# Hybrid decoder block: the second norm turned by DMA in every tile, and the first gate products in column quarters

## The edit

- The scratch tensor, its stores and the reads from it are gone. All tiles read chunks 16 to 20 as float32.
- In the first tile too the second norm's blocks are turned by DMA; TensorE's 64 turns and the eight evictions behind them are gone.
- In every tile chunk 18, the third of the FFN, is asked for only when the fourth block of the second norm is turned.
- The g weights (chunks 0 and 1) lie in memory as two column halves each. In the first tile these four quarters are four loads that start at once, all eight blocks of x are asked for without a wait, and TensorE takes turns and 256-column products in a fixed list. The silu goes to a float32 area in `mem`, and VectorE multiplies by the gain afterwards.
- In the first tile all q products come before all k products. The decay part of the constants is loaded later.

```diff
-
-
-KEPT = range(16, 21)
...
+FIRST = (("T", 0), (0, 0), ("T", 1), (0, 1), (1, 0), ("T", 2), (1, 1), (0, 2), (1, 2), ("T", 3), (2, 0), (2, 1), (0, 3),
+         ("T", 4), (1, 3), (2, 2), (0, 4), ("T", 5), (1, 4), (2, 3), (0, 5), ("T", 6), (1, 5), (2, 4), (0, 6), ("T", 7),
+         (2, 5), (1, 6), (0, 7), (2, 6), (1, 7), (2, 7), (3, 0), (3, 1), (3, 2), (3, 3), (3, 4), (3, 5), (3, 6), (3, 7))
+SQUARE_AT = {(0, 1): 3, (0, 2): 4, (2, 0): 5, (0, 3): 6, (0, 4): 7}
+
+
+def rotation(s, j, tb):
+
+    return 2 * NTB * s + (NTB * j + tb if s == 0 else 2 * tb + j)
...
+        if s == 0:
+            for j, tb in FIRST:
+                if j == "T":
+                    n1(0, tb)
+                else:
+                    big("first", j, tb)
             for tb in range(NTB):
-                if s == 0 and i == 0:
-                    n1(0, tb)
-                big("g", s, i, tb)
-        for tb in range(NTB):
-            big("q", s, tb)
-            big("k", s, tb)
+                big("q", s, tb)
+            for tb in range(NTB):
+                big("k", s, tb)
+        else:
+            for i in range(2):
+                for tb in range(NTB):
+                    big("g", s, i, tb)
+            for tb in range(NTB):
+                big("q", s, tb)
+                big("k", s, tb)
         n = 0
         for tb in range(NTB):
...
-            if s == 0 and tb >= 2:
-                little("n2", s, tb - 2)
...
-                        if s == 0 and u == 0 and half == 0 and n in (0, 2):
-                            little("n2", s, 6 + n // 2)
...
-    kept_d = nc.dram_tensor("kept", [len(KEPT), 128, 4096], BF16, kind="Internal").ap()
...
+            if s == 0 and c < 2:
+                return ("first", 2 * c + 1, 7)
...
             for tb in range(NTB):
-                if tb == 2:
-                    sp.wait_ge(l_ring[0], 16)
                 sp.dma_start(out=xr[tb], in_=x_block(0, tb)).then_inc(l_x0[tb], 16)
                 if tb == 0:
                     sp.dma_start(out=ident[:], in_=id_d).then_inc(l_id, 16)
-                    sp.dma_start(out=cf[:], in_=cf_d).then_inc(l_cf, 16)
+                    sp.dma_start(out=cf[:, 0:116], in_=cf_d[:, 0:116]).then_inc(l_cf, 16)
             load_row(0)
             load_angles(0)
             sp.wait_ge(l_ring[3], 16)
+            sp.dma_start(out=cf[:, 116:628], in_=cf_d[:, 116:628]).then_inc(l_dec, 16)
...
-                for tb in range(NTB):
-                    transpose_q(s, tb)
-                    transpose_k(s, tb)
+                if s == 0:
+                    for tb in range(NTB):
+                        transpose_q(s, tb)
+                    for tb in range(NTB):
+                        transpose_k(s, tb)
+                else:
+                    for tb in range(NTB):
+                        transpose_q(s, tb)
+                        transpose_k(s, tb)
...
-                if s > 0:
-                    for tb in range(NTB):
-                        transpose_norm2(s, tb)
+                for tb in range(NTB):
+                    transpose_norm2(s, tb)
...
-                pe.wait_ge(l_ring[p % NRING], 16 * (p // NRING + 1))
+                pe.wait_ge(l_ring[p % NRING], 16 * (p // NRING + (p % NRING > 1)))
...
+            def first_product(j, tb):
+                i, half = divmod(j, 2)
+                w = ring[i][:, :].rearrange("p (h k c) -> p h k c", h=2, k=8)[:, half]
+                pb = claim("first", j, tb)
+                if tb == 0:
+                    pe.wait_ge(l_first[j], 16)
+                pe.wait_ge(*free("n1", 0, tb))
+                gemm(pb[:, 0:256], [(hT[:, kc, tb * 128:(tb + 1) * 128], w[:, kc, :]) for kc in range(8)], full("first", j, tb)[0])
+
+            def gate_product(w, s, i, tb):
+                pb = claim("g", s, i, tb)
+                gemm(pb[:].rearrange("p (h c) -> p h c", h=2), [(hT[:, kc, tb * 128:(tb + 1) * 128], w[:, :, kc, :]) for kc in range(8)],
+                     full("g", s, i, tb)[0])
...
+                if s == 0:
+                    for j, tb in FIRST:
+                        if j == "T":
+                            norm1T(0, tb)
+                        else:
+                            first_product(j, tb)
+                else:
+                    for i in range(2):
+                        weights(s, C_G + i)
+                        w = ring[(s * NCH + i) % NRING][:, :].rearrange("p (h k c) -> p h k c", h=2, k=8)
+                        for tb in range(NTB):
+                            if i == 0:
+                                pe.wait_ge(t_n1[tb], 16 * s)
+                            gate_product(w, s, i, tb)
+                wq = weights(s, C_Q)
+                if s > 0:
+                    wk = weights(s, C_K)
                 if s == 0:
                     pe.wait_ge(s_init, 4)
-                for tb in range(NTB):
-                    rows(wq, tb, "q", s, tb)
-                    rows(wk, tb, "k", s, tb)
+                if s == 0:
+                    for tb in range(NTB):
+                        rows(wq, tb, "q", s, tb)
+                    wk = weights(s, C_K)
+                    for tb in range(NTB):
+                        rows(wk, tb, "k", s, tb)
+                else:
+                    for tb in range(NTB):
+                        rows(wq, tb, "q", s, tb)
+                        rows(wk, tb, "k", s, tb)
...
-                    if s == 0 and tb >= 2:
-                        norm2T(s, tb - 2)
...
                                 for tb in range(4 * half, 4 * half + 4):
-                                    if s == 0:
-                                        pe.wait_ge(*free("n2", s, tb))
-                                    else:
-                                        pe.wait_ge(t_n2[tb], 16 * s)
+                                    pe.wait_ge(t_n2[tb], 16 * (s + 1))
                             for n in range(8):
                                 cols(w[n // 4], n % 4, h2T, half, "up", s, u, half, n)
-                                if s == 0 and u == 0 and half == 0 and n in (0, 2):
-                                    norm2T(s, 6 + n // 2)
...
-                if tb >= 2 and s == 0:
-                    act.wait_ge(*full("n1", 0, tb - 2))
-                elif tb >= 2:
+                if tb >= 2 and s > 0:
                     act.wait_ge(t_n1[tb - 2], 16 * s)
-                act.activation(out=xn[tb % 2], in_=x_src(s, tb), func=AF.Square, accum_out=ssq[0][:, tb:tb + 1]).then_inc(s_sq1, 1)
+                elif tb >= 4:
+                    act.wait_ge(s_sq1, tb - 3)
+                squares = pbf[:, tb % 4, :] if s == 0 else xn[tb % 2]
+                act.activation(out=squares, in_=x_src(s, tb), func=AF.Square, accum_out=ssq[0][:, tb:tb + 1]).then_inc(s_sq1, 1)
...
-                    for tb in range(4):
+                    for tb in range(3):
                         norm1_a(0, tb)
-                for i in range(2):
-                    for tb in range(NTB):
-                        n = 16 * s + 8 * i + tb
-                        if s == 0 and i == 0 and 1 <= tb <= 4:
-                            norm1_a(0, tb + 3)
-                        if n >= 4:
+                    for j, tb in FIRST:
+                        if j == "T":
+                            continue
+                        act.wait_ge(*full("first", j, tb))
+                        act.activation(out=silu0[:, tb, j * 256:(j + 1) * 256], in_=bank("first", j, tb)[:, 0:256],
+                                       func=AF.Silu).then_inc(free("first", j, tb)[0], 1)
+                        if (j, tb) in SQUARE_AT:
+                            norm1_a(0, SQUARE_AT[j, tb])
+                else:
+                    for i in range(2):
+                        for tb in range(NTB):
+                            n = 16 * s + 8 * i + tb
                             act.wait_ge(s_sg, n - 3)
-                        act.wait_ge(*full("g", s, i, tb))
-                        act.activation(out=scr[:, (tb % 4) * 512:(tb % 4 + 1) * 512], in_=bank("g", s, i, tb)[:],
-                                       func=AF.Silu).then_inc(free("g", s, i, tb)[0], 1)
+                            act.wait_ge(*full("g", s, i, tb))
+                            act.activation(out=scr[:, (tb % 4) * 512:(tb % 4 + 1) * 512], in_=bank("g", s, i, tb)[:],
+                                           func=AF.Silu).then_inc(free("g", s, i, tb)[0], 1)
                 if s == 0:
                     act.wait_ge(l_cf, 16)
                     act.wait_ge(s_init, 5)
+                    act.wait_ge(s_sg, 16)
                 n = 0
                 for tb in range(NTB):
...
 
             def norm1_evict(s, tb):
 
+                if tb == 0:
+                    dve.wait_ge(l_cf, 16)
                 dve.wait_ge(*full("n1", s, tb))
                 dve.tensor_tensor(out=hT[:, :, tb * 128:(tb + 1) * 128],
                                   in0=bank("n1", s, tb)[:].bitcast(BF16).rearrange("p (k c) -> p k c", k=8),
```

(164 more changed lines are left out.)

3 lines of the change are left out of this document (removed).

## What the kernel has to compute

```python
h = rmsnorm(x, ln_mix)
z = h @ w_in                      # q | k | v | g | pool channels | branch gates
ret = retention_chunkwise(rotary(q) * 128 ** -0.5, rotary(k), v)   # chunks of 128, 4 heads
ret_n = group_norm(ret) * gn_gain
y_ret = (silu(g) * ret_n) @ w_ret_up
y_pool = multiscale_pool(pu, pool_w, pool_scale) @ w_pool_up
gates = sigmoid(gate_logits + b_gate)
x = x + (gates[..., :D] * y_ret + gates[..., D:] * y_pool) @ w_o
h2 = rmsnorm(x, ln_mlp)
x = x + square(relu(h2 @ w_up)) @ w_down          # 1024 -> 4096 -> 1024
return rmsnorm(x, ln_final)                       # x: 4096 rows x 1024 per core
```

## The kernel as it stood

| | before |
|---|---|
| median of 3 runs | 1867.71 us (1867.17 to 1867.97) |
| profiled execution | 1865.33 us, span 1863.8 us |
| TensorE busy | 1833.9 us (98%) |
| VectorE, ScalarE, GpSimd busy | 862.2, 613.9, 603.8 us |
| chain that ended last | TensorE 96%, DMA 2% |
| weight chunks from float32 | 110, median 11.2 us to landing |
| weight chunks from the bf16 scratch | 15, median 7.6 us to landing |

### Profiler output for the unedited kernel

How to read it: one execution, slowest core, us unless ns; L and a number is a source line. 1 busy time by engine, 2 the same in 40 slices (tenths; PEclk the granted TensorE clock), 3 DMA queues, 4 the chain that set the end, 5 groups by cost and what they waited for, 6 DMA issues and landing times.

```text
span 1863.8 us, 26656 instructions; the slowest of 8 cores (1858.1 to 1863.8 us)
## 1 busy us (share of the span) xinstructions
PE 1833.9 (98%) x8840; PEld 855.5 (46%) x8840; DVE 862.2 (46%) x1538; ACT 613.9 (33%) x1112; POOL 603.8 (32%) x738
## 2 busy tenths in 40 slices
PE   5999999999999999999999999999999999999998
PEld 2454444444445544444444554444444454444443
DVE  5536562344653555224454455423365355533225
ACT  3175233122426514222243650312222554131122
POOL 2516423222052642322205454223312355331120
PEclk9999999999999999999999999999999999999999
DMA  8985786776868556547677566746668566653542
GB/s 176 167 129 74 180 148 140 131 135 92 182 105 121 92 147 193 91 67 138 103 169 124 86 94 194 159 69 108 119 136 150 86 82 114 181 113 57 80 69 91
DMA packets 255749, 227.81 MB, mean 122 GB/s; under 512 B 123328, under 2 KB 235968, under 8 KB 254848
## 3 DMA queue, kind: packets, MB, share of 16 engines
q0 software_dynamic: 120096, 139.73, 45.5%
q1 hardware_dynamic: 135520, 86.36, 19.6%
HBM read 288.97 MB, written 23.07 MB: 167 GB/s over the span
## 4 chain that ended last, share of the span: by engine, by line
PE 96%; DMA 2%; DVE 0%; POOL 0%; issue 0%; ACT 0%; DVEq 0%; POOLq 0%; ACTq 0%; SPq 0%
PE ps L424 93%; DMA ring<-wall 2%; PE ps L471 1%; PE ps L472 1%; PE ps L480 1%; PE ps L459 0%; PE ps L430 0%; DMA gx<-x 0%; ACT kx L600 0%; POOL scr L1032 0%; POOL ptmp L1032 0%; DVE mem L779 0%; DVE stat L841 0%; DVE gx L795 0%; POOL stat L1018 0%
## 5 line engine op out<-in xcount | busy, mean ns | idle before, releaser
L424 PE MATMUL ps<-ring,hT 128*128 128x512 bf16 x2048 | 452.2, 381 | 2.9 <-DMA ring<-wall 2.6
L424 PE MATMUL ps<-sgh,ring 128*128 128x512 bf16 x2048 | 444.3, 379 | 0.0
L424 PE MATMUL ps<-ring,mem 128*128 128x512 bf16 x2048 | 444.0, 379 | 0.0
L805 DVE TENSOR_TENSOR gx<-ps,gx 128x512 f32<-128x512 f32 x320 | 219.4, 689 | 221.1 <-PE ps L424 220.9
L424 PEld LDWEIGHTS ps<-ring,hT 128*128 128x128 bf16 x2048 | 200.3, 98 | 242.2 <-issue 9.8
L424 PEld LDWEIGHTS ps<-ring,mem 128*128 128x128 bf16 x2048 | 200.4, 98 | 241.6
L424 PEld LDWEIGHTS ps<-sgh,ring 128*128 128x128 bf16 x2048 | 200.3, 98 | 240.9
L728 ACT ACTIVATE scr<-ps 128x512 f32<-128x512 f32 x256 | 152.8, 597 | 456.2 <-PE ps L424 456.2
L424 PE MATMUL ps<-hT,ring 128*128 128x512 bf16 x1280 | 294.7, 379 | 0.0
L1069 POOL DMA_DIRECT2D ring<-wall x110 | 101.6, 924 | 515.4 <-PE ps L424 485.6
L967 DVE TENSOR_TENSOR mem<-scr 128x512 bf16<-128x512 f32 x128 | 90.6, 708 | 347.4 <-ACT scr L728 347.4
(11 more groups left out here) (94 smaller groups left out, 1340.0 us busy)
## 6 DMA issues: line engine op xcount, KB each, us to landing
ring<-wall POOLq DMA_DIRECT2D x110, 1024.0 KB, 11.2
gx<-x SPq DMA_DIRECT2D x40, 512.0 KB, 6.4
out<-gx SPq DMA_DIRECT2D x31, 512.0 KB, 3.1
ring<-kept POOLq DMA_DIRECT2D x15, 1024.0 KB, 7.6
vzx<-x SPq DMA_DIRECT2D x24, 512.0 KB, 6.8
kept<-ring POOLq DMA_DIRECT2D x5, 1024.0 KB, 5.2
ring<-wpf POOLq DMA_DIRECT2D x3, 1024.0 KB, 7.0
cst<-ang SPq DMA_DIRECT2D x4, 512.0 KB, 10.6
```

The lines of the kernel that those rows point to most:

```text
L424: ins = pe.matmul(out, lhsT=lhsT, rhs=rhs, start=i == 0, stop=i == len(pairs) - 1)
L805: dve.tensor_tensor(out=x_, in0=bank(*name)[:], in1=x_, op=ALU.add).then_inc(free(*name)[0], 1)
```

## Expected

TensorE was taken to bound the kernel, waiting some 22 us, nearly all in the first 45 us. Sum: 1867.7 - 8 (opening) - 4.9 (turns) = 1855 us, range 1849 to 1863 us.

## Measured

Faster: a run takes 0.56% less time than it did.

| | before | after |
|---|---|---|
| median of 4 runs each | 1867.44 us | 1856.75 us (1855.85 to 1857.21) |
| ratio after to before | | 0.9944, 95% interval 0.9930 to 0.9959 |
| profiled execution, its span | 1865.33 us, 1863.8 us | 1855.85 us, 1854.1 us |
| spans of the eight cores | 1858.1 to 1863.8 us | 1850.0 to 1854.1 us |
| memory read, written | 288.97, 23.07 MB | 304.70, 17.83 MB |

The account below looks back on a forecast made before the run.

Parts of the forecast that it names:

- two gains with nothing given back: Whole kernel: 8 us from tile 0's opening and 4.9 us from the second norm's turns, taken off 1867.7 us.
- the opening gains about 8 us: Tile 0's opening: the gate stage ends near 52 us instead of 60 us, a gain of about 8 us.
- a start near 12 us: Tile 0's opening: TensorE's work starts near 12 us; before, the first gate product started at 17.26 us.
- some 4 us lost to a slow clock: Tile 0's opening: early matmuls at about half pace cost some 4 us, as before the change.
- 2 us to arrivals: Tile 0's opening: 2 us lost to arrivals, counted towards the gate stage's end near 52 us.
- the turns and products: Tile 0's opening: the columns cost 128 x 0.227 = 29 us and the 64 turns about 5 us.
- the streaming of x and the quarters together: Tile 0's opening: all x blocks and four half-chunks of weights stream at once; part of the 8 us gain.
- the 64 turns leave TensorE, 4.9 us: Tile 0's second norm: its 64 turns leave TensorE, saving 4.9 us.
- weights wanted sooner may bring back a wait ahead of the values: After tile 0's opening: later weight chunks are wanted 8 us earlier, so part of that may return as a wait.
- DMA turns are hidden: Tile 0's second norm: turns by DMA should be hidden, as in tile 1, whose first up product has no wait.
- the float32 reads cost nothing: Every tile, chunks 16 to 20: heavier float32 loads near the turns, counted as nothing; third chunk wanted 28 us later.
- The way to a slower kernel that the prediction named: Float32 loads delay DMA turns, some 4 us per tile at first up products; opening gains nothing: 1879 us; slower 0.07.

## Afterwards

### Why the prediction was right, and which of its terms were off

**Forecast: 1855 us, 12.9 us faster, from two gains with nothing given back. Measured: 1856.75 us, 10.7 us faster.** The direction and the two sources were right. The main cause of the gain is the new opening. The first scaled values copy on ScalarE, at the start of the values stage, comes 8.7 us earlier on the slowest core (89.93 to 81.22 us) and 6.5 us earlier on the median core. On the slowest core TensorE's waits in the opening, for turned rows and for weights, fell from 21.5 to 15.7 us in all.

**Forecast: the opening gains about 8 us, the gate stage ending near 52 us after a start near 12 us, with some 4 us lost to a slow clock and 2 us to arrivals.** The first product started at 13.53 us and the last gate activation at 51.38 us, where it had been 60.09 us. The end fits better than its terms, and that is in part luck. The start came 1.5 us later and the waits behind it were 3.2 us, not 2; the turns and products took some 31 us and not 34 us. The clock's part was about 3 us: 24 matmuls of 256 columns in 1.86 + 3.33 us where 24 later ones took 2.78 us, and two turns of 1.01 us where later ones took 0.61 us. The same sum for the kernel before gives 5.5 us, so most of what the shorter waits don't explain of the 8.7 us is less work at half pace. The Trainium skill gives TensorE's clock two levels, 1.2 and 2.4 GHz (TensorE: Matmul & The Clock Gate, Part 1, "What's actually happening"). The durations agree with that, eight matmuls of 256 columns taking 1.86 us at 13.53 us and 1.04 us at 22.63 us; the profile's clock column shows 1.00 for both, so here the level is inferred from the durations alone.

**The reason was half told.** The prediction named the streaming of x and the quarters together without saying that each needs the other. With x held back until chunk 0 had landed, the kernel took 6.2 us longer; with quarters merged to whole chunks, x still early, 5.8 us longer. The first scaled values copy then came at 87.7 and 86.9 us (median core) against 87.5 us before the change and 81.0 us with it. TensorE takes turns and products in one fixed list, so the later of rows and weights holds up both. The Trainium skill says that each DMA engine takes turns between the queues that have work, a packet at a time (DMA: Bandwidth & Descriptors, "Queues, rings and completion order"). The runs fit that without showing it. The product on a whole chunk 0 started at 20.72 us with x streaming beside it and at 17.26 us in the kernel before, where the later x blocks and chunk 1 were held back.

**Forecast: the 64 turns leave TensorE, 4.9 us. This term was mis-sized: it measured 4.0 us.** In the group's busy time of 4.9 us each turn's end is counted behind its successor's start, and the eight turns of a block put only about 0.45 us between the products around them (in the kernel before, turns of the second norm started at 255.01 us and the next product at 255.45 us). On every core the two stretches around the turns shrank by 2.7 and 1.3 us. With this half of the change alone the kernel was 3.5 us faster (ratio 0.9981, 0.9970 to 0.9991).

**Forecast: weights wanted sooner may bring back a wait ahead of the values, and nothing is counted for it. This is the step that failed.** No wait came at the values. It came 94 us behind their first copy, at chunk 12, the pooling weights: 2.26 us on the slowest core against 0.81 us before, and on two cores, which became the slowest, the products behind it fell back another 1.7 us at the lower of TensorE's two clock levels (granted clock 0.55 over the 3.77 us behind the wait on one of them). From the values to the last folded product the slowest core took 3.0 us longer than before. With that one load asked for 3.6 us sooner no core waited there and the kernel took 1854.0 us, against 1856.9 us for the unchanged one beside it. The reason was another one too. The load is placed by GpSimd's own program, and it was asked for 81.0 us behind the first scaled values copy instead of 80.3 us, while it is needed 92.0 us behind it in both. That makes 0.6 us of the 1.45 us by which the wait grew on the slowest core; the rest is its landing (13.1 us against 12.3 us), which took 10.6 to 13.4 us on the eight cores before and 10.9 to 13.5 us after. With x held back, and the opening as late as before, the load still came at 81.0 us, and seven cores waited up to 2.8 us; so the earlier opening isn't what made the wait grow. Which edit delays the load, and what sets the landing on a core, was not isolated.

**Forecast: DMA turns are hidden and the float32 reads cost nothing, as chunk 18 is wanted only 28 us after the up products begin.** The outcome was right: no up product waits. The reason was incomplete. What hides the turns is that chunk 18 is kept out of their way; that it is wanted late only makes this free. With it asked for at once the slowest core waited 8.6 us in total at the first up products of the four tiles, and the kernel was 8.6 us slower than with it held back, which is most of the whole gain. The way to a slower kernel that the prediction named was real, with waits of 1.35 to 2.77 us and not 4 us on that core: it was closed by one wait in the load order.

### What to carry to other kernels

When an engine works through a fixed list fed by two streams, shorten the first wait of both at once; here one without the other brought the end of the opening forward by -0.2 and +0.6 us, so tested alone the idea would have been dropped. A load that isn't wanted soon still costs if it shares the DMA engines with a transfer that has 3 or 4 us to spare: measure the spare time of each late transfer, and put bulk loads behind it. Compare on all cores how long ahead of its use each load is asked for, before and after: here one that was tight already slipped by 0.6 us, and the slowest cores were among those that waited for it.

### What the runs showed of the hardware

- The price of a short wait jumps. After waits of 2.2 and 2.3 us for chunk 12, cores 0 and 5 took 17.8 and 17.7 us from the first to the last folded product; core 3, after a wait of 2.6 us, took 16.1 us, as the cores without a wait did. So nearly the same pause did or didn't bring the lower clock level, worth 1.7 us. In the profiles of the other kernels with the new opening a wait of 1.96 us for this chunk brought it and one of 2.79 us didn't; of the 15 such waits from 1.96 us up, 8 did.
- One more chunk asked for as float32 (1 MB of bf16 landed) beside the DMA turns took away the 3.7 us that the fourth turn of tile 1 had to spare and 1.35 us beyond it on the slowest core; another core of the same execution waited only 0.7 us in all four tiles together.
- The same load, asked for at the same point of the program, landed after 10.9 us on one core and after 13.5 us on another of the same execution.
- 15 chunks for each core read as float32 instead of bf16 (15.7 MB more read, 5.2 MB fewer written) changed nothing in tiles 1 to 3: from tile 1's first up product to tile 3's it was 909.1 us before and 909.1 us after.
